# Low parts of the expert weight units: all twelve on VectorE, none on GpSimd

## What was changed

The low parts of units 5 and 10 are made on VectorE, in their place in its loop, by the same instruction as the other ten. Their semaphore goes, and TensorE and the loading queue wait for VectorE's count alone.

```diff
--- before.py
+++ after.py
@@ -304,7 +304,6 @@
         e_raw = [sem(f"e_raw{i}") for i in range(6)]
         e_hi = sem("e_hi")
         e_lo = sem("e_lo")
-        e_lop = sem("e_lop")
         e_unit = sem("e_unit")
         e_b1 = [sem("e_b10"), sem("e_b11")]
         e_main = sem("e_main")
@@ -343,7 +342,6 @@
         N_S, N_LD, N_LA, N_CD, N_CA = 5, 11, 10, 4, 2
 
         R_MASK, R_WD, R_RANK, R_SLOT, R_PASS = 7, 12, 24, 33, 44
-        POOL_UNITS = (5, 10)
         TERMS = 9
         PAR_DONE = 2 + 5 + (TERMS - 1) + 6
         ZEROED = 3
@@ -424,10 +422,7 @@
 
         def lo_count(p, v):
 
-            if v % 12 in POOL_UNITS:
-                return e_lop, len(POOL_UNITS) * p + (len(POOL_UNITS) * (v // 12) + POOL_UNITS.index(v % 12) + 1)
-            before = sum(w % 12 not in POOL_UNITS for w in range(v + 1))
-            return e_lo, (12 - len(POOL_UNITS)) * p + before
+            return e_lo, 12 * p + v + 1
 
         def unit_hi(v):
             return (whi[:, v % 4] if v % 4 < 3 else whi3[:, :, :]).rearrange("p k n -> p (k n)")
@@ -691,12 +686,6 @@
                                         bass.IndirectOffsetOnAxis(ap=idx_g[:, blk:blk + 1], axis=0))\
                     .then_inc(e_gat, 16)
 
-            def lo(p, v):
-
-                pool.wait_ge(e_hi, 12 * p + v + 1)
-                pool.tensor_tensor(unit_lo(v), (rawA if v % 6 < 3 else rawB)[:, v % 3, :], unit_hi(v).bitcast(f32),
-                                   ALU.subtract).then_inc(e_lop, 1)
-
             pool.wait_ge(s_tabc, 2)
             pool.wait_ge(s_pad, 48)
             pool.tensor_copy(idx_g[:, :], idx_tab[:, 0:2]).then_inc(e_idx, 1)
@@ -734,13 +723,11 @@
                                 pool.indirect_dma_start(xpad[:, :], None, zero_d,
                                                         bass.IndirectOffsetOnAxis(ap=idx_g[:, 1:2], axis=0))\
                                     .then_inc(e_gat, 16)
-                            lo(p, POOL_UNITS[0])
 
                             pool.wait_ge(e_scat, 32 * p + 32)
                             pool.sem_inc(e_free, 1)
                             pool.tensor_copy(idx_s[:, :], idx_tab[:, ds(2 * p, 2)]).then_inc(e_w, 1)
                             pool.tensor_copy(wcur[:, :], wgt_tab[:, ds(2 * p, 2)]).then_inc(e_w, 1)
-                            lo(p, POOL_UNITS[1])
                         with pool.If(nb == 2):
                             pool.wait_ge(e_w, 2 * p + 2)
                             pool.wait_ge(e_y, 4 * p + 4 + 3)
@@ -1469,8 +1456,6 @@
             assert r == R_PASS, r
             def lo(p, v):
 
-                if v % 12 in POOL_UNITS:
-                    return
                 dve.wait_ge(e_hi, 12 * p + v + 1)
                 V.tensor_tensor(unit_lo(v), (rawA if v % 6 < 3 else rawB)[:, v % 3, :], unit_hi(v).bitcast(f32),
                                 ALU.subtract).then_inc(e_lo, 1)
```

## The program it belongs to

```python
def clamped_swiglu_expert(xb, w1, b1, w2, b2):
    hgu = xb @ w1 + b1
    g, u = jnp.split(hgu, 2, axis=-1)
    g = jnp.minimum(g, SWIGLU_LIMIT)
    u = jnp.clip(u, -SWIGLU_LIMIT, SWIGLU_LIMIT)
    return ((u + 1.0) * (g * jax.nn.sigmoid(SWIGLU_ALPHA * g))) @ w2 + b2
...
    x_blocks = x_pad[slot_tok].reshape(n_blocks, MOE_BLOCK, d)
...
    y = lax.map(run_block, (x_blocks, block_e)).reshape(n_slots, d)
    y = y * slot_w[:, None].astype(y.dtype)
    out = jnp.zeros((n_tok + 1, d), y.dtype).at[slot_tok].add(y)[:n_tok]
```

## Where the time went without the edit

| | before |
|---|---|
| time, median of 3 runs | 2746.78 us |
| lowest, highest | 2743.33, 2748.81 us |
| span of the profiled execution (its own time is not recorded apart from its span) | 2744.7 us |
| busy: TensorE | 2383.9 us (87%) |
| busy: VectorE | 1835.3 us (67%) |
| busy: ScalarE | 1225.5 us (45%) |
| busy: GpSimd | 748.2 us (27%) |

### Profiler output for the unedited kernel

How to read it: one execution, slowest core, us unless ns; L and a number is a source line. 1 busy time by engine, 2 the same in 40 slices (tenths; PEclk the granted TensorE clock), 3 DMA queues, 4 the chain that set the end, 5 groups by cost and what they waited for, 6 DMA issues and landing times.

```text
span 2744.7 us, 33115 instructions
## 1 busy us (share of the span) xinstructions
PE 2383.9 (87%) x10108; PEld 1837.3 (67%) x10109; DVE 1835.3 (67%) x1557; ACT 1225.5 (45%) x1121; POOL 748.2 (27%) x428
## 2 busy tenths in 40 slices
PE   6888787965898989999899899889989989999971
PEld 3564556761687768787688678767877767788861
DVE  4543314552768786867866876788678687766695
ACT  2343312122544554545544554555455454544452
POOL 1000000015323342322422432243234232422242
PEclk8999998955899999999999999999999999999995
DMA  8212232263768796967976976898689697866697
GB/s 266 85 38 81 81 100 66 87 242 112 233 221 290 245 338 220 304 210 239 352 225 219 301 263 222 285 312 282 222 274 312 224 335 248 278 223 217 222 327 264
DMA packets 315612, 621.65 MB, mean 226 GB/s; under 512 B 25862, under 2 KB 37126, under 8 KB 315578
## 3 DMA queue, kind: packets, MB, share of 16 engines
q1 hardware_dynamic: 295978, 562.37, 58.1%
q0 software_dynamic: 17280, 54.61, 10.0%
q10 hardware_dynamic: 2320, 4.21, 0.4%
HBM read 576.38 MB, written 44.75 MB: 226 GB/s over the span
## 4 chain that ended last, share of the span: by engine, by line
PE 65%; DVE 13%; issue 8%; DMA 5%; ACT 5%; POOL 2%; ACTq 1%; SPq 0%; DVEq 0%; POOLq 0%
PE bank L1860 15%; PE bank L1862 15%; PE bank L1861 15%; DVE wlo L1475 4%; PE bank L1632 4%; PE bank L1633 4%; PE bank L1634 3%; DVE u_sb L1533 3%; PE bank L1604 3%; DMA rawB<-in_expert_w_dram 2%; PE bank L1872 2%; ACT whi L1013 1%; POOL slot_d L685 1%; PE bank L1841 1%; PE bank L1789 1%
## 5 line engine op out<-in xcount | busy, mean ns | idle before, releaser
L1860 PE MATMUL bank<-whi,xTh 128*128 128x512 f32 x1632 | 653.2, 400 | 51.1 <-POOL wlo L697 42.5
L1862 PE MATMUL bank<-whi,xTl 128*128 128x512 f32 x1632 | 650.2, 398 | 0.0
L1861 PE MATMUL bank<-wlo,xTh 128*128 128x512 f32 x1632 | 648.2, 397 | 0.0
L1475 DVE TENSOR_TENSOR wlo<-rawA,whi 128x2048 fp32r<-128x2048 f32 x213 | 485.7, 2287 | 183.5 <-ACT whi L1013 183.2
L1013 ACT ACTIVATE whi<-rawA 128x2048 fp32r<-128x2048 f32 x213 | 405.9, 1913 | 315.3 <-PE bank L1862 229.7
L1013 ACT ACTIVATE whi<-rawB 128x2048 fp32r<-128x2048 f32 x210 | 398.3, 1913 | 276.2 <-PE bank L1862 194.8
L697 POOL TENSOR_TENSOR wlo<-rawB,whi 128x2048 fp32r<-128x2048 f32 x70 | 322.1, 4602 | 615.3 <-ACT whi L1013 614.9
L1475 DVE TENSOR_TENSOR wlo<-rawB,whi 128x2048 fp32r<-128x2048 f32 x140 | 318.8, 2288 | 169.2 <-ACT whi L1013 169.0
L1860 PEld LDWEIGHTS bank<-whi,xTh 128*128 128x128 f32 x1632 | 309.8, 190 | 134.7 <-POOL wlo L697 50.3
L1860 PE MATMUL bank<-whi,HTh 128*128 128x512 f32 x816 | 338.0, 414 | 35.5 <-DVE HTl L1543 35.5
L1861 PEld LDWEIGHTS bank<-wlo,xTh 128*128 128x128 f32 x1632 | 309.8, 190 | 72.3
(11 more groups left out here) (251 smaller groups left out, 2635.2 us busy)
## 6 DMA issues: line engine op xcount, KB each, us to landing
rawA<-in_expert_w_dram SPq DMA_DIRECT2D x213, 1024.0 KB, 8.5
rawB<-in_expert_w_dram SPq DMA_DIRECT2D x213, 1024.0 KB, 10.3
b1s<-in_expert_b_dram SPq DMA_DIRECT2D x142, 256.0 KB, 4.8
rawA<-in_w_ada_dram SPq DMA_DIRECT2D x24, 1024.0 KB, 5.5
h_d<-T SPq DMA_DIRECT2D x9, 512.0 KB, 2.9
rawA<-in_w_in_dram SPq DMA_DIRECT2D x8, 512.0 KB, 6.2
rawA<-in_w_out_dram SPq DMA_DIRECT2D x4, 1024.0 KB, 5.9
T<-in_x_dram SPq DMA_DIRECT2D x16, 256.0 KB, 2.9
```

What stands on the lines that cost most here:

```text
L1475: V.tensor_tensor(unit_lo(v), (rawA if v % 6 < 3 else rawB)[:, v % 3, :], unit_hi(v).bitcast(f32), ALU.subtract).then_inc(e_lo, 1)
L1860: mm(dst, ah[:, blk, k0 + k, :], wh, start=k0 + k == 0, stop=False)
L1861: mm(dst, ah[:, blk, k0 + k, :], wl, start=False, stop=False)
L1862: last = mm(dst, al[:, blk, k0 + k, :], wh, start=False, stop=end and k == KU - 1)
```

## Timing with the edit

The kernel now needs 1.9% less time.

| | before | after |
|---|---|---|
| time, median of 4 runs each | 2745.28 us | 2694.09 us |
| lowest, highest | 2743.33, 2748.81 us | 2691.30, 2697.09 us |
| profiled execution: its own time, and span | -, 2744.7 us | 2691.30, 2689.3 us |

The changed kernel is faster: the ratio is 0.9814, with a 95% interval of 0.9802 to 0.9826, or 51 us.

A forecast was written before the change was run, and what follows sets the result against it. TensorE was taken to bound two-block passes, so only one-block passes, with VectorE held during GpSimd's subtractions, could gain: 53 us at most, less 10 us for transfers, so 2746.8 - 43 = 2704 us, range 2682 to 2735.

The forecast's parts named there:

- VectorE freed of about 100 us: Over all passes: 260 us of excess in gate operation and clamp removed, 160 us of units added, 2.8 us per pass.
- Two-block passes can't be shortened: In the 16 two-block passes TensorE is busy for all 70.2 us, so changes to other engines gain nothing.
- At most 53 us to be had: On the path that sets the end, only the 19 one-block passes count, at 2.8 us each.
- 10 us taken off for transfers: One-block passes: 13.5 MB in 45.0 us would need about 40 us with full queues; gain cut by 10 us.
- The unit done sooner: Units moved to VectorE are done 2.3 us after their high part, not GpSimd's 4.60 us; no gain counted.
- The way to the other side: Where TensorE or transfers limit, added units delay the activation chain, 19 passes x 1 us: about 2766 us; slower 0.06.

## Looking back

### Why the prediction was right

The change moved two of twelve subtractions per pass from GpSimd to VectorE, and the kernel went from 2745.3 to 2694.1 us (ratio 0.9814, 0.9802 to 0.9826); 2704 us had been forecast, in a range of 2682 to 2735. The main cause is the one it named: while GpSimd subtracted, VectorE's gate operation and clamp stood still. They took 2093 and 1571 ns on average before and 685 and 427 ns after. With all units on VectorE and a subtraction of the same size given to GpSimd on scratch data that nobody waits for, the kernel took 2793.0 us, 99 us more than without it, and the clamp took 3.33 us beside it where it takes 0.43 us alone. With unit 10 alone back on GpSimd, where TensorE never waited for GpSimd's result and only the loading queue did, up to 2.1 us at a time, the kernel took 2707.9 us, 14 us more than the changed kernel, with the clamp at 1541 ns. And with no subtraction on GpSimd but the two units as late as before, it took 2704.0 us: about 40 of the 51 us come from the end of the hold. That the number was hit so closely is in part luck, as the points below show.

The Trainium skill, "SBUF — State Buffer", section "🔬 SBUF: two separate sides", says that VectorE and GpSimd share one pair of ports as an exclusive lock, taken for a whole instruction by whoever starts first; that on VectorE's side the modes with two ports need it, and instructions with two SBUF inputs, the latter only against a GpSimd instruction that reads SBUF. The traces agree on which instructions are held, in five pairs. Beside a GpSimd subtraction the gate operation (two SBUF inputs) and the clamp (one input, 0.43 us for what the bias addition does in 0.68 us) are held, in one case each to 5.36 and 3.33 us; the bias addition (one of its two inputs in PSUM) never took over 0.70 us in any of its 204 executions in the kernel before; and beside GpSimd memsets the clamp was held, to 1.03 us in one case, while the gate operation stayed at 0.69 us at most. On who goes first, the recorded starts differ from that section: of the 33 gate operations held in the kernel before, 17 start ahead of GpSimd's subtraction (the one of 5.36 us by 0.23 us) and still end after it. Starts on GpSimd are rough in the profile, so this stays open.

Point by point:

- VectorE freed of about 100 us, from 260 us of hold less 160 us of units: it was 107.7 us, and the two operations lost 260.5 us. Right.
- Two-block passes can't be shortened, as TensorE is busy throughout: right. From TensorE's first product of a pass to that of the next, the 16 of them took 1118.3 us before and 1118.4 after, with 0.1 us idle in all. The holds in them, 112 of the 261 us, cost nothing.
- At most 53 us to be had, as 19 one-block passes can each gain no more than the 2.8 us by which VectorE is freed: too low a bound. By the same mark the 19 passes lost 56.1 us in all, and the ten behind a two-block pass 4.2 us each. Part of it is that 2.8 us averages over both kinds of pass: in the one-block passes the gate operation and the clamp were held 7.8 us per pass, against 4.6 us of units, which frees 3.2 us. The rest I read so, and no run takes it apart: a hold of up to 4.7 us sits in the middle of a chain, before the unit, the bias and the clamp that follow it, while the 2.28 us units that replace it mostly fill time that was not on the path. Leaving the two units out altogether, so that VectorE is busy another 147 us less, took 2684.9 us, at most 9 us below the changed kernel.
- 10 us taken off for transfers: the mechanism was right and the term too small. The eight one-block passes behind another one-block pass gained 1.2 us each where those behind a two-block pass gained 4.2 us, so (4.2 - 1.2) x 8 = 24 us were not gained. In such a pass the DMA share is 1.02 at 359 GB/s (one of 45.0 us moves 16.2 MB, not the 13.5 MB of the pass that was forecast from), and with half the bytes per unit they shrank from 44.7 to 40.4 us on average, at the same work of the engines. A bound too low and a deduction too small pull opposite ways; that they largely cancelled is luck, and it is why the forecast gain of 43 us came near the measured 51 us.
- The unit done sooner, 2.3 instead of 4.6 us after its high part, was named and not counted. It is worth about 10 us: with TensorE and the loads made to wait as long as before, but for memsets instead of a subtraction, the kernel took 2704.0 us, 10 us above the changed kernel (12 by the ratios, give or take 5). This came although TensorE's wait for the late signal was 81.7 us in that run. What lateness costs while the hold is there too was not measured.
- The way to the other side, added units that delay the activation chain: did not happen. TensorE's wait for the end of that chain (u_sb) fell from 54.3 to 22.4 us.

On the rate in such a pass: the Trainium skill, "SBUF — State Buffer", section "🎯 Summary: rules for kernel authors", names about 358 GB/s for transfers between HBM and SBUF as the figure to estimate with. The 359 GB/s of the saturated pass agree.

What stays open: one unit back on GpSimd costs 22 us (unit 5) or 14 us (unit 10), together 36 us, and both cost 51 us; no run shows why they don't add up. With half the bytes loaded, one-block passes still take about 40 us while TensorE is busy 35 to 38 us of them. The chain from a landed unit over ScalarE's rounding to TensorE is a candidate; no run took it apart.

### What to carry to other kernels

A subtraction given to GpSimd to unload VectorE is not free for VectorE: here GpSimd's 322 us of subtracting cost VectorE 260 us of standing still, when doing the same work itself cost it 160 us. Before moving elementwise work to GpSimd, look in the trace for VectorE instructions with the same shape but two very different durations, and judge the move by where on the chain the long ones sit: of the 261 us of holds here, the 112 us in passes that TensorE filled cost nothing. A large wait for one releaser says little of what its removal brings; add up all the waits of the engine that sets the end, before and after.

### What was not expected of the hardware

- GpSimd's memsets, which read nothing, held the clamp too, up to 3.96 us for 0.43, which one memset of 1.81 us can't account for, but two back to back can; the gate operation beside the same memsets took 0.69 us at most.
- GpSimd's subtraction of a scratch tile from itself took 3.7 us on average, that of two different tiles 4.6 us, at the same size.
- The hold seems to work both ways: before, a GpSimd copy of a 128x2 table took 2.25 us beside a VectorE subtraction of 2.28 us that had started 0.07 us earlier, and other executions of the same copy took 0.65 or 0.18 us. In the changed kernel this copy is short (1402 ns on average before, 244 ns after) and the copy ahead of it is long instead (642 and 1058 ns), as it now falls beside a subtraction. That this is the same hold was not tested apart.
- With a subtraction that nobody needed on GpSimd, TensorE's instructions took longer too: in the same one-block pass it was busy 39.7 us at a granted clock of 0.89, where it had been busy 37.3 us at 0.96. It had idled more in that pass, 8.2 us against 3.5 us.
